# Both feed-forward layers of a two-layer encoder trunk as seven block products instead of eight

## The chip, the core and the metric

One core of one Trainium2 chip runs the whole program. The metric is the device time of the program in microseconds (us), as the median of several executions. All matrices are float32; the matrix products run on TensorE (PE) with both operands split into a rounded high part and a low remainder, VectorE is DVE, ScalarE is ACT, GpSimd is POOL, and SP issues the weight loads.

## What is computed

The trunk has 1024 features and 528 tokens (16 meta tokens ahead of 512). Layer 0 is a state-space mixer with a gated linear unit, layer 1 windowed attention; each is followed by a feed-forward layer. The change touches the two feed-forward layers, in layer 0 over 528 tokens and in layer 1 over the 512 real ones:

```python
D_FF = -(-8 * D_MODEL // (3 * 256)) * 256          # 2816
def rms_norm(x, g):
    return x * rsqrt(mean(x * x, axis=-1) + 1e-5) * g
def swiglu_ffn(h, w_gate, w_up, w_down):
    return (silu(h @ w_gate) * (h @ w_up)) @ w_down
h_res = h_res + swiglu_ffn(rms_norm(h_res, ln_ffn[i]), w_gate[i], w_up[i], w_down[i])
```

## The kernel before

Features lie on the 128 partitions, tokens along the free dimension. A matrix product is made in tiles: 128 contraction rows by 128 outputs of weights are the stationary operand, up to 512 tokens stream past them. For each tile there are three matmuls: high weights by high inputs, high by low, low by high (`product`, L1380). With 528 tokens each of these is two matmuls, of 256 and 272 columns, into two PSUM banks; with 512 tokens it is one.

Weights come in loads of 1024 rows by 256 outputs (1 MB) into one half of `raw`. A "quad" is four output blocks from two such loads. ScalarE rounds the weights of one output block, 128 partitions by 1024 elements, into `w_high` (`round_weights`, L587), VectorE subtracts them from the raw ones into `w_low` (`split_weights`, L945), and TensorE takes them. Two blocks are held at a time, so that the next is made while TensorE works on this one.

In the up part of a feed-forward layer there are 11 quads: two gate blocks, two up blocks. VectorE scales a gate block by the row of reciprocal root means (`rstd_row`, L1224), ScalarE applies silu (L819), GpSimd scales the gate once more for the up product (L562), VectorE multiplies (L1230), and ScalarE and VectorE split the result into `a_high` and `a_low` (L823, L1233). All 22 blocks of activations are kept. In the down part each pair of outputs takes 22 contraction blocks from four loads, and the result is added to `residual` (L1243). The next norm's inputs and squares (`updated`) are made right behind each addition.

The order on each engine is written out by hand and kept by semaphores: `w_rounded`, `w_split`, `w_used` for the weights, `pre_ready`, `gate_ready`, `up_taken`, `a_split`, `added` for the rest. An engine takes its instructions strictly in this order; one that waits holds up all behind it. The loads are issued by SP in their order, each as soon as its half of `raw` has been split.

## Time and profile before

| | us |
|---|---|
| median of 3 executions | 1177.77 |
| lowest, highest | 1177.47, 1181.88 |
| profiled execution, span | 1177.9 |
| TensorE busy | 1140.4 (97%) |
| VectorE busy | 553.8 (47%) |
| ScalarE busy | 412.4 (35%) |
| GpSimd busy | 174.8 (15%) |

The span runs from the first to the last instruction. An engine's busy time counts its instructions from start to end; a wait for a semaphore does not count. Instructions that follow one another without a wait overlap a little in these records, so the time between their starts is shorter than their length. Matmuls overlap more: what one costs is read from the length of an unbroken run and its count.

### The profile page before, as it was taken

What the parts mean: (1) busy time and instruction counts of PE and PEld (TensorE: products, weight loads), DVE (VectorE), ACT (ScalarE), POOL (GpSimd) and SP (SyncE); (2) the same over time, 40 slices, a digit from 0 to 9 for tenths busy, and PEclk for the clock granted to TensorE, in tenths of its full rate; (3) what the DMA queues carried; (4) which work ended last, traced back from release to release, by engine and by line L of the source; (5) the groups of instructions that cost most, each with busy time, mean ns of one, the idle gap of its engine ahead of it and who ended that gap; (6) DMA issues with size and microseconds to landing.
All of it is one profiled execution on the core that took longest, in us unless ns stands there. A gap on an engine that the chain in (4) does not pass through costs nothing.

```text
span 1177.9 us, 20443 instructions
## 1 busy us (share of the span) xinstructions
PE 1140.4 (97%) x8362; PEld 1025.8 (87%) x8362; DVE 553.8 (47%) x845; ACT 412.4 (35%) x701; POOL 174.8 (15%) x114
## 2 busy tenths in 40 slices
PE   5799999999999999999999899989999999999998
PEld 5688899999999999999999676678888888888887
DVE  7978444443344333444334355455443434434444
ACT  6823232332222222233323455443322223223332
POOL 4699000011111111100000000001111111110000
PEclk9999899999999999999999999999999999999999
DMA  7164333222323232222323211022333233223332
GB/s 141 24 163 111 87 109 108 72 89 91 98 80 100 78 107 71 76 83 91 98 81 126 72 37 42 32 72 72 108 107 99 79 107 107 75 73 97 98 98 94
DMA packets 119387, 104.63 MB, mean 89 GB/s; under 512 B 21868, under 2 KB 117216, under 8 KB 119008
## 3 DMA queue, kind: packets, MB, share of 16 engines
q1 hardware_dynamic: 110120, 99.85, 27.9%
q10 hardware_dynamic: 9216, 4.06, 1.5%
q8 instruction: 37, 0.61, 0.2%
q14 instruction: 14, 0.11, 0.0%
HBM read 98.11 MB, written 5.24 MB: 88 GB/s over the span
## 4 chain that ended last, share of the span: by engine, by line
PE 90%; DVE 4%; DMA 2%; ACT 1%; POOL 1%; issue 1%; SPq 0%; ACTq 0%; DVEq 0%; POOLq 0%
PE banks L1380 79%; PE banks L1520 1%; PE banks L1457 1%; PE banks L1510 1%; PE banks L1731 1%; PE banks L1734 1%; PE banks L1752 1%; PE banks L1721 1%; PE banks L1458 1%; DMA y_dram<-y_act 1%; PE banks L1746 1%; PE banks L1472 0%; POOL col_mag L499 0%; PE banks L1720 0%; ACTq L719 0%
## 5 line engine op out<-in xcount | busy, mean ns | idle before, releaser
L587 ACT CAST w_high<-raw 128x1024 fp32r<-128x1024 f32 x186 | 195.0, 1049 | 572.1 <-PE banks L1380 572.1
L945 DVE TENSOR_TENSOR w_low<-raw,w_high 128x1024 fp32r<-128x1024 f32 x186 | 228.2, 1228 | 208.3 <-ACT w_high L587 208.3
L1380 PE MATMUL banks<-x_high,w_high 128*128 128x512 f32 (+2 forms) x1184 | 321.0, 324 | 1.0 <-DVE x_low L1173 1.0
L1380 PE MATMUL banks<-x_high,w_low 128*128 128x512 f32 (+2 forms) x1184 | 318.5, 322 | 0.0
L1380 PE MATMUL banks<-x_low,w_high 128*128 128x512 f32 (+2 forms) x1184 | 317.7, 321 | 0.0
L1380 PEld LDWEIGHTS banks<-x_high,w_high 128*128 128x128 f32 x1184 | 198.9, 189 | 19.4 <-issue 2.2
L1380 PEld LDWEIGHTS banks<-x_low,w_high 128*128 128x128 f32 x1184 | 198.9, 188 | 16.1
L1380 PEld LDWEIGHTS banks<-x_high,w_low 128*128 128x128 f32 x1184 | 198.2, 188 | 16.8
L1380 PE MATMUL banks<-a_high,w_high 128*128 128x256 f32 (+2 forms) x533 | 141.2, 318 | 0.0
L1380 PE MATMUL banks<-a_low,w_high 128*128 128x256 f32 (+2 forms) x533 | 141.1, 318 | 0.0
L1380 PE MATMUL banks<-a_high,w_low 128*128 128x256 f32 (+2 forms) x533 | 141.1, 318 | 0.0
L562 POOL TENSOR_TENSOR gate<-gate,rstd_row 128x528 f32<-128x528 f32 (+1 forms) x44 | 79.3, 1802 | 389.9 <-ACT gate L819 389.9
L1380 PEld LDWEIGHTS banks<-a_low,w_high 128*128 128x128 f32 x533 | 89.3, 188 | 6.8
L1380 PEld LDWEIGHTS banks<-a_high,w_high 128*128 128x128 f32 x533 | 89.3, 188 | 6.7
L1380 PEld LDWEIGHTS banks<-a_high,w_low 128*128 128x128 f32 x533 | 89.2, 188 | 6.6
L1230 DVE TENSOR_TENSOR prod<-banks,gate 128x528 f32<-128x528 f32 (+1 forms) x44 | 30.8, 700 | 131.7 <-PE banks L1380 131.7
L1224 DVE TENSOR_TENSOR gate<-banks,rstd_row 128x528 f32<-128x528 f32 (+1 forms) x44 | 30.6, 699 | 127.8 <-PE banks L1380 120.0
L553 POOL TENSOR_TENSOR rstd<-mean_sq,neg_half 88x6 f32<-88x6 f32 (+1 forms) x3 | 3.7, 1225 | 447.8 <-DVE mean_sq L1201 447.8
L1380 PE MATMUL banks<-glu_high,w_high 128*128 128x256 f32 x224 | 47.6, 294 | 0.7 <-DVE glu_low L1124 0.7
L1380 PE MATMUL banks<-glu_low,w_high 128*128 128x256 f32 x224 | 46.7, 290 | 0.0
L1380 PE MATMUL banks<-glu_high,w_low 128*128 128x256 f32 x224 | 46.4, 289 | 0.0
L1380 PEld LDWEIGHTS banks<-glu_high,w_high 128*128 128x128 f32 x224 | 36.0, 193 | 1.5 <-DVE glu_low L1124 0.9
(288 smaller groups left out, 1249.3 us busy)
## 6 DMA issues: line engine op xcount, KB each, us to landing
raw<-in_ffn_w_gate SPq DMA_DIRECT2D x22, 1024.0 KB, 5.3
raw<-in_ffn_w_up SPq DMA_DIRECT2D x22, 1024.0 KB, 5.3
raw<-in_ffn_w_down SPq DMA_DIRECT2D x16, 768.0 KB, 4.4
raw<-in_ffn_w_down SPq DMA_DIRECT2D x16, 640.0 KB, 4.1
raw<-in_attn_w_qkv SPq DMA_DIRECT2D x6, 1024.0 KB, 5.0
k_toep<-k_dram SPq DMA_DIRECT2D x64, 64.0 KB, 2.6
raw<-in_ssm_w_glu_b SPq DMA_DIRECT2D x4, 1024.0 KB, 5.5
raw<-in_ssm_w_glu_a SPq DMA_DIRECT2D x4, 1024.0 KB, 5.8
```

The source lines that it names most:

```text
L562: nc.gpsimd.tensor_tensor(gate[:, j, a:e], gate[:, j, a:e], rstd_row[:, a:e], ALU.mult).then_inc(gate_scaled, 1)
L587: nc.scalar.copy(high[:, j], raw[:, slot, :, j * P:(j + 1) * P]).then_inc(w_rounded, 1)
L945: nc.vector.tensor_tensor(low[:, j], raw[:, slot, :, j * P:(j + 1) * P], high[:, j], ALU.subtract).then_inc(w_split, 1)
L1224: TT(tokens_of(gate[:, j], n), bank_view(2 * j, n), tokens_of(rstd_row[:], n), ALU.mult).then_inc(pre_ready, 1)
L1230: TT(tokens_of(prod[:, j], n), bank_view(4 + 2 * j, n), tokens_of(gate[:, j], n), ALU.mult).then_inc(up_taken, 1)
L1380: ins = nc.tensor.matmul(banks[:, bank + h, b0:b0 + cn], w[:, j, k, :], xx[:, first_k + k, c0 + base:c0 + base + cn], start=start and k == ...
L1457: nc.tensor.matmul(o, inj[:, r_, i].rearrange("p t q -> p (t q)"), ident[:], start=True, stop=False)
L1458: ins = nc.tensor.matmul(o, inj_t[:, r_, 1 - i].rearrange("p t q -> p (t q)"), (ident if i else neg_ident)[:], start=False, stop=True)
L1510: nc.tensor.matmul(banks[:, 6 + j, r_ * C:(r_ + 1) * C], k_toep[:, b % 2, 2 * r_ + j, :], u_state[:, b * GB + 2 * r_ + j, :], start=True, ...
L1520: ins = nc.tensor.matmul(banks[:, 6 + j, r_ * C + 1:(r_ + 1) * C], read[hs, b % 3, r_, i, 1:T + 1].rearrange("p t q -> p (t q)"), state[hs ...
L1721: ins = nc.tensor.matmul(o[:, META:], q, keys[:, first:first + BAND], start=True, stop=True)
L1731: nc.tensor.transpose(banks[0:w, 6, i * P:(i + 1) * P], prob_b[:, s % 2, i, 0:w], ident[:])
```

## The change

A unit is now 256 outputs by up to 8 contraction blocks. Output blocks and contraction blocks are taken in pairs and tokens in two halves (264 or 256 each), and the product of the resulting 2 by 2 blocks is formed by seven products instead of eight. In `unit_products` they are seven parts of 12 matmuls each (three for each of four pairs) with 264 or 256 columns.

The weights' side needs four sums of blocks per pair: GpSimd makes two at once (`sums13`) and one (`sum2`), VectorE one (`sum4`). Three raw blocks and the four sums are rounded by ScalarE in five instructions and split by VectorE in five (column: two raw blocks, 1024 elements; sums: 1024; s2, corner, s4: 512 each). Each of them is held once.

The inputs' side needs three blocks and four sums too. For the feed-forward input they are made once per layer (`pair_first`, `pair_second`), for the activations after each up unit (`up_products`, `split_acts`). On the outputs' side ScalarE copies three partial results out of PSUM (`copy_parts`, `copy_sum`), and VectorE puts three of the quarters together from them (`first_corner`, `last_corner`, `low_corner`); the fourth comes straight out of the last part. TensorE waits for copies and corners inside a unit, as four parts go through one bank.

Activations are kept for five pairs of blocks only, so the down part is cut into three stages (3, 4 and 4 pairs) that lie between the ups (4, 4 and 3 pairs of units); in each stage all four pairs of outputs are added to `residual`, scaled by `rstd_row`, since a gate is scaled once only and the second scaling of L562 is gone. The last stage also makes the next norm's inputs and squares. The attention layer's inputs have tensors of their own. The loops over units are written out on ScalarE, VectorE, GpSimd and SP. The very end of the program works on quarters (`last_quarter`) in place of two halves of the last product.

The core of the diff:

```diff
+STAGES = ((0, 3), (3, 7), (7, 11))
+SLOTS = 5
+UPS = ((0, 4), (4, 8), (8, 11))
...
+            def load_unit(layer, unit, src):
+                g = UNITS * layer + unit
+                if unit < 2:
+                    sp.wait_ge(w_split, 4 * (N_GLU if layer == 0 else QUAD_WO + 2) - 2 + 2 * unit)
+                else:
+                    sp.wait_ge(s13_made, g - 1)
+                    sp.wait_ge(s2_made, g - 1)
+                    sp.wait_ge(s4_made, g - 1)
+                    sp.wait_ge(t_split, 5 * (g - 2) + 4)
+                sp.dma_start(raw[:, g % 2, 0:2 * pairs_of(unit), :], src).then_inc(unit_loaded[g % 2], 16)
...
-                with pool.Fori(0, N_UP, 1) as i:
-                    for j in range(2):
-                        pool.wait_ge(gate_ready, 2 * i + (2 * it0 + j + 1))
-                        nc.gpsimd.tensor_tensor(gate[:, j, a:e], gate[:, j, a:e], rstd_row[:, a:e], ALU.mult).then_inc(gate_scaled, 1)
...
+            def sums13(g, kp):
+                pool.wait_ge(unit_loaded[g % 2], 16 * (g // 2 + 1))
+                if g >= 1:
+                    pool.wait_ge(t_split, 5 * (g - 1) + (5 if g % UNITS == 1 else 2))
+                w = blocks_of(g, kp)
+                nc.gpsimd.tensor_tensor(s13[:, 0:kp], w[:, :, 0::3, :], w[:, :, 1, :].unsqueeze(2).to_broadcast([P, kp, 2, P]),
+                                        ALU.add).then_inc(s13_made, 1)
+            def sum2(g, kp):
+                pool.wait_ge(s13_made, g + 1)
+                if g >= 1:
+                    pool.wait_ge(t_split, 5 * (g - 1) + 3)
+                    pool.wait_ge(s4_made, g)
+                nc.gpsimd.tensor_tensor(s24[:, 0, 0:kp], blocks_of(g, kp)[:, :, 0, :], s13[:, 0:kp, 1, :], ALU.add).then_inc(s2_made, 1)
...
+            def round_s2(g, kp):
+                if g % UNITS > 0:
+                    act.wait_ge(part_done, 7 * (g - 1) + 3)
+                act.wait_ge(s2_made, g + 1)
+                nc.scalar.copy(w2_high[:, 0, 0:kp, :], s24[:, 0, 0:kp, :]).then_inc(t_rounded, 1)
+            def round_column(g, kp):
+                if g % UNITS > 0:
+                    act.wait_ge(part_done, 7 * (g - 1) + 4)
+                act.wait_ge(unit_loaded[g % 2], 16 * (g // 2 + 1))
+                nc.scalar.copy(col_high(w_high, kp), blocks_of(g, kp)[:, :, 0::2, :]).then_inc(t_rounded, 1)
...
+                def round_acts(i):
+                    it, parity = N_UP * layer + i, (up_unit(i) + 1) % 2
+                    for m, (c, bank) in enumerate(((B11, X_BANK[parity]), (B22, V_BANK[parity]), (B21, W_BANK[parity]))):
+                        act.wait_ge(act_ready, 3 * it + m + 1)
+                        nc.scalar.copy(acts[:, i % SLOTS, c, :], bank_part(bank, n)).then_inc(act_rounded, 1)
+                def round_act_sums(i):
+                    nc.scalar.copy(acts[:, i % SLOTS, T1:, :], act_t[:, :, 0:h]).then_inc(act_rounded, 1)
...
+                def unit_behind_acts(unit, i):
+                    copy_parts(UNITS * layer + unit)
+                    round_acts(i)
+                    copy_sum(UNITS * layer + unit)
+                    round_act_sums(i)
+                    prepare(unit + 1)
+                def up_behind_gate(unit, i):
+                    copy_parts(UNITS * layer + unit)
+                    silu(i)
+                    copy_sum(UNITS * layer + unit)
+                    prepare(unit + 1)
...
+            def sum4(g, kp):
+                dve.wait_ge(s2_made, g + 1)
+                if g % UNITS > 0:
+                    dve.wait_ge(t_split, 5 * g)
+                TT(s24[:, 1, 0:kp], blocks_of(g, kp)[:, :, 2, :], s24[:, 0, 0:kp], ALU.add).then_inc(s4_made, 1)
...
+                def first_corner(g, out):
+                    dve.wait_ge(part_done, 7 * g + 4)
+                    dve.wait_ge(part_copied, 3 * g + 1)
+                    TT(out, bank_part(X_BANK[g % 2], n), copied_part(0, n), ALU.add).then_inc(c11_made, 1)
...
+                def gate_unit(i):
+                    g, kp = UNITS * layer + up_unit(i), pairs_of(up_unit(i) + 1)
+                    first_corner(g, gate_part(n, 0, 0))
...
+                    sum4(g + 1, kp)
+                    last_corner(g, gate_part(n, 1, 1))
...
+                    split_column(g + 1, kp)
+                    low_corner(g, gate_part(n, 1, 0))
+                    split_sums(g + 1, kp)
+                    split_s2(g + 1, kp)
...
+                    dve.wait_ge(part_done, 7 * g + 7)
+                    TT(gate_part(n, 0, 1), bank_part(Y_BANK[g % 2], n), rstd_part(n, 1), ALU.mult).then_inc(set_free, 1)
+                    split_corner(g + 1, kp)
+                    split_s4(g + 1, kp)
+                    dve.wait_ge(c21_made, g + 1)
+                    TT(gate_part(n, 0, 0), gate_part(n, 0, 0), rstd_part(n, 0), ALU.mult)
+                    TT(gate[:, 1, 0:n], gate[:, 1, 0:n], rstd_row[:, t0:L], ALU.mult).then_inc(gate_pre, 1)
+                def up_body(i):
+                    g, kp = UNITS * layer + up_unit(i) + 1, pairs_of(up_unit(i) + 2)
+                    first_corner(g, bank_part(X_BANK[g % 2], n))
+                    sum4(g + 1, kp)
+                    last_corner(g, bank_part(V_BANK[g % 2], n))
+                    split_column(g + 1, kp)
+                    low_corner(g, bank_part(W_BANK[g % 2], n))
+                    split_sums(g + 1, kp)
+                    split_s2(g + 1, kp)
+                    dve.wait_ge(part_done, 7 * g + 7)
+                    dve.wait_ge(gate_on, N_UP * layer + i + 1)
+                    TT(cross, bank_part(Y_BANK[g % 2], n), gate_part(n, 0, 1), ALU.mult)
+                def up_products(i):
+                    g, it = UNITS * layer + up_unit(i) + 1, N_UP * layer + i
+                    corner, low, far = (bank_part(b[g % 2], n) for b in (X_BANK, W_BANK, V_BANK))
+                    dve.wait_ge(c21_made, g + 1)
+                    TT(corner, corner, gate_part(n, 0, 0), ALU.mult)
+                    TT(low, low, gate_part(n, 1, 0), ALU.mult)
+                    mark(TT(far, far, gate_part(n, 1, 1), ALU.mult))
+                    dve.wait_ge(dve_step, steps[0])
+                    TT(act_t[:, 0, 0:h], corner, cross, ALU.subtract).then_inc(act_ready, 1)
+                    TT(act_t[:, 2, 0:h], cross, far, ALU.subtract)
+                    dve.wait_ge(act_ready, 3 * it + 1)
+                    STT(act_t[:, 1, 0:h], act_t[:, 0, 0:h], -1.0, far, ALU.mult, ALU.subtract).then_inc(act_ready, 1)
+                    dve.wait_ge(act_ready, 3 * it + 2)
+                    TT(act_t[:, 3, 0:h], low, act_t[:, 1, 0:h], ALU.add).then_inc(act_ready, 1)
+                def split_acts(i):
+                    g, it = UNITS * layer + up_unit(i) + 1, N_UP * layer + i
+                    for m, (c, bank) in enumerate(((B11, X_BANK[g % 2]), (B22, V_BANK[g % 2]), (B21, W_BANK[g % 2]))):
+                        dve.wait_ge(act_rounded, 4 * it + m + 1)
+                        TT(acts_low[:, i % SLOTS, c, :], bank_part(bank, n), acts[:, i % SLOTS, c, :],
+                           ALU.subtract).then_inc(act_split if c != B21 else set_free, 1)
+                    dve.wait_ge(act_rounded, 4 * it + 4)
+                    TT(acts_low[:, i % SLOTS, T1:, :], act_t[:, :, 0:h], acts[:, i % SLOTS, T1:, :], ALU.subtract).then_inc(act_split, 1)
...
+                    TT(gate_part(n, 0, 0), corner, rstd_part(n, 0), ALU.mult)
+                    TT(gate_part(n, 1, 0), low, rstd_part(n, 0), ALU.mult)
+                    TT(gate_part(n, 1, 1), far, rstd_part(n, 1), ALU.mult).then_inc(set_free, 1)
+                    if s > 0:
+                        dve.wait_ge(down_added, 2 * KB * layer + KB * s)
+                    dve.wait_ge(set_free, g + 1)
                     for j in range(2):
...
+                        TT(residual[:, 2 * o + j, t0:L], residual[:, 2 * o + j, t0:L], gate[:, j, 0:n],
+                           ALU.add).then_inc(down_added if s < len(STAGES) - 1 else added, 1)
...
+            def unit_products(g, parity, x, slots, n, first=0, need_b11=None, need_all=None, mean_at=None, spread_at=None):
+                y, w, v = Y_BANK[parity], W_BANK[parity], X_BANK[parity]
+                if first == 0:
+                    pe.wait_ge(set_free, g - 1)
+                pe.wait_ge(t_split, 5 * g + (4 if first == 1 else 1))
+                part(col, 0, x, slots, B11, y, n, start=True, need=need_b11)
...
+                pe.wait_ge(t_split, 5 * g + (5 if first == 1 else 2))
+                part(sums, 0, x, slots, T3, w, n, start=True, need=need_all)
+                pe.wait_ge(t_split, 5 * g + (5 if first == 1 else 3))
+                pe.wait_ge(part_copied, 3 * g + 1)
+                part(w2, 0, x, slots, T2, y, n)
+                part(col, 1, x, slots, B21, v, n, start=True)
...
+                pe.wait_ge(part_copied, 3 * g + 3)
+                part(sums, 1, x, slots, T1, y, n)
+                pe.wait_ge(t_split, 5 * g + (5 if first == 1 else 4))
+                part(w2, 1, x, slots, T4, w, n)
+                pe.wait_ge(t_split, 5 * g + 5)
+                pe.wait_ge(c22_made, g + 1)
+                part(w2, 2, x, slots, B22, y, n)
...
```

## Rows read from the trace of the kernel before

**Rows 1.** The page: busy times, TensorE's granted clock, L1380's group with idle time.
```profile
PE 1140.4 (97%) x8362; PEld 1025.8 (87%) x8362; DVE 553.8 (47%) x845; ACT 412.4 (35%) x701; POOL 174.8 (15%) x114
...
PEclk9999899999999999999999999999999999999999
...
L1380 PE MATMUL banks<-x_high,w_high 128*128 128x512 f32 (+2 forms) x1184 | 321.0, 324 | 1.0 <-DVE x_low L1173 1.0
```
**Rows 2.** The chain that ended last: start us, us, what.
```profile
247.76 380.39 PE banks L1380 x3120
...
819.41 348.45 PE banks L1380 x1551
```
**Rows 3.** Stages: length, busy us of each engine, clock, DMA.
```profile
core 0: us, PE busy (x) PEld busy (x) DVE busy (x) ACT busy (x) POOL busy (x), PEclk, DMA share, GB/s
238.64:495.00 256.36, 256.36 (x2112) 256.36 (x2113) 100.03 (x118) 71.80 (x90) 41.15 (x23) 1.00 0.27 87
495.00:628.00 133.00, 133.00 (x1090) 133.00 (x1089) 56.35 (x58) 43.59 (x48) 0.00 (x0) 1.00 0.30 96
...
655.00:770.00 115.00, 108.53 (x1054) 75.52 (x1054) 55.06 (x152) 59.02 (x213) 0.00 (x0) 0.99 0.11 38
```
**Rows 4.** Groups by line and shape, VectorE: busy us, mean ns, idle before.
```profile
L945 DVE TENSOR_TENSOR w_low<-raw,w_high 128x1024 fp32r<-128x1024 f32 x186 | 228.2, 1228 | 208.3 <-ACT w_high L587 208.3
L1230 DVE TENSOR_TENSOR prod<-banks,gate 128x528 f32<-128x528 f32 x22 | 15.6, 708 | 70.1 <-PE banks L1380 70.1
...
L1191 DVE TENSOR_TENSOR residual<-residual,prod 128x528 f32<-128x528 f32 x8 | 10.0, 1248 | 0.3
...
L1332 DVE TENSOR_TENSOR o_low<-banks,o_high 128x256 fp32r<-128x256 f32 x16 | 6.7, 419 | 4.4 <-ACT o_high L890 4.4
```
**Rows 5.** Timeline, VectorE, 71 to 74 us: start us, us, what.
```profile
71.99 0.70 DVE L1142 TENSOR_TENSOR zt<-banks,turn 128x520 f32<-128x520 f32 x1
72.61 0.70 DVE L1143 TENSOR_TENSOR banks<-banks,turn 128x520 f32<-128x520 f32 x1
73.34 0.43 DVE L1146 TENSOR_TENSOR state<-banks,zt 128x260 f32<-128x260 f32 x1
73.69 0.42 DVE L1147 TENSOR_TENSOR state<-banks,zt 128x260 f32<-128x260 f32 x1
```
**Rows 6.** Timeline, GpSimd, 66 to 72 us.
```profile
66.59 1.19 POOL L519 TENSOR_TENSOR turn<-turn,turn_t 128x512 f32<-128x512 f32 x1
...
71.62 2.37 POOL L534 TENSOR_TENSOR read<-read,read_t 128x1024 f32<-128x1024 f32 x1
```
**Rows 7.** Timeline, GpSimd and VectorE, around 112 and 251 us.
```profile
111.67 1.92 POOL L532 TENSOR_TENSOR read_t<-c_cross,power_im 128x1024 f32<-128x1024 f32 x1
...
111.86 2.30 DVE L1124 TENSOR_TENSOR glu_low<-y_feat,glu_high 128x528 fp32r<-128x528 f32 x1 [0.77 <-ACT glu_high L725]
...
250.43 1.33 POOL L562 TENSOR_TENSOR gate<-gate,rstd_row 128x528 f32<-128x528 f32 x1 [8.33 <-ACT gate L819]
251.91 2.11 POOL L562 TENSOR_TENSOR gate<-gate,rstd_row 128x528 f32<-128x528 f32 x1 [0.16 <-ACT gate L819]
...
251.33 1.51 DVE L945 TENSOR_TENSOR w_low<-raw,w_high 128x1024 fp32r<-128x1024 f32 x1 [1.57 <-ACT w_high L587]
```
**Rows 8.** Timeline, VectorE and GpSimd, 45 to 48 us.
```profile
45.04 1.15 DVE L1118 TENSOR_TENSOR d_diag<-d_diag,gain_diag 32x512 f32<-32x512 f32 x1
46.22 1.44 DVE L1119 TENSOR_TENSOR d_diag<-d_diag,diag_mask 32x512 f32<-32x512 f32 x1
...
45.60 1.52 POOL L518 TENSOR_TENSOR turn_t<-coarse_pair,fine_cross 128x512 f32<-128x512 f32 x1
```
**Rows 9.** Groups by line and shape, ScalarE.
```profile
L587 ACT CAST w_high<-raw 128x1024 fp32r<-128x1024 f32 x186 | 195.0, 1049 | 572.1 <-PE banks L1380 572.1
...
L819 ACT ACTIVATE gate<-gate 128x528 f32<-128x528 f32 x22 | 14.1, 640 | 0.0
...
L890 ACT CAST o_high<-banks 128x256 fp32r<-128x256 f32 x16 | 6.0, 375 | 2.2 <-PE banks L1752 2.2
```
**Rows 10.** The page: DMA issues, KB each, us to landing.
```profile
raw<-in_ffn_w_gate SPq DMA_DIRECT2D x22, 1024.0 KB, 5.3
```

More of the change, by code:

```diff
@@ L837, in feed_forward @@
                 if layer == 0:
-                    with act.Fori(0, N_DOWN, 1) as i:
-                        down(i, False)
-                else:
-                    with act.Fori(0, N_DOWN - 1, 1) as i:
-                        down(i, False)
-                    for off in range(6):
-                        round_weights(QUAD_DOWN[layer] + 2 * (N_DOWN - 1), 2 + off)
-                    updated(adds0 + KB - 2, KB - 2, n, gain)
-                    for h in range(2):
-                        r_h = half_tokens(h)
-                        act.wait_ge(added, adds0 + KB - 1 + h + 1)
-                        nc.scalar.activation(gate[:, 0, r_h], residual[:, KB - 1, r_h], ACT.Square).then_inc(squared, 1)
@@ L1618, in last_mean @@
                     nc.tensor.matmul(banks[:, MEAN_BANKS[h], t:t + 1], sq_sum[:, tokens], ones[:, 0:1], start=True, stop=False)
[L1619 removed]
+                    for j in range(2):
+                        ins = nc.tensor.matmul(banks[:, MEAN_BANKS[h], t:t + 1], last_sq[:, j, t * P:(t + 1) * P], ones[:, 0:1],
+                                               start=False, stop=j == 1)
                 ins.then_inc(mean_summed, 1)
@@ L1688, in _, with part @@
-            feed_forward(0, L, N_GLU, KB, 0, [(gate_ready, 2 * N_GLU - 1), (gate_ready, 2 * N_GLU)])
-            first_quad(QUAD_KV, 1, L, [(added, 2 * KB - 1), (added, 2 * KB)], None)
+            col = (col_high(w_high, KP), col_high(w_low, KP))
+            sums = (sum_high(w_high, KP), sum_high(w_low, KP))
+            w2 = tuple(w[:].rearrange("p s k c -> p k s c") for w in (w2_high, w2_low))
+            def part(w, i, x, slots, c, bank, n, start=False, need=None):
+                for m, slot in enumerate(slots):
+                    if need is not None:
+                        need(m)
+                    for a, b in ((0, 0), (0, 1), (1, 0)):
+                        ins = nc.tensor.matmul(bank_part(bank, n), w[a][:, m, i, :], x[b][:, slot, c, :],
+                                               start=start and m == 0 and a == b, stop=m == len(slots) - 1 and a == 1,
+                                               skip_group_check=not start)
+                ins.then_inc(part_done, 1)
```

695 lines of the change are left out of this document (487 added, 208 removed).

## Prediction

> **What bounds the kernel now.** I read the page first: TensorE is busy for 97% of the span, VectorE for 47%, and TensorE's clock is granted in full in nearly every slice [rows 1]. The chain of waits says where: each feed-forward layer is one unbroken TensorE run of L1380, of which 380.39 us in layer 0 and 348.45 us in layer 1 stand in one piece [rows 2]. So TensorE alone bounds both layers. The stage table shows what lies beside it: in layer 0's up part VectorE works 100.03 us of 256.36 and GpSimd 41.15; in its down part VectorE works 56.35 of 133 and GpSimd nothing [rows 3].
>
> TensorE's price per matmul: 380.39/3120 = 0.1219 us for halves of 256 and 272 columns. In layer 1, 348.45 us hold 1551 matmuls, 30 of them short; a full 512-column one comes to 0.2268. The slope between the two (0.423 ns a column) gives 0.1186 for 256 columns.
>
> **TensorE's term.** A pair of output blocks (256 outputs) over 8 contraction blocks took 96 half matmuls in layer 0 and 48 full ones in layer 1. As a unit of seven parts it takes 7 x 4 x 3 = 84 short ones. A layer has 22 up units of 84, 4 down units of 63 and 8 of 84: 2772. Before: 3168 x 0.1219 = 386.2 and 1584 x 0.2268 = 359.2. After: 337.9 and 328.8. TensorE's own saving is 48.3 + 30.4 = 79 us. A part lasts 1.46 us, a unit 10.24; a gate-and-up pair of units may take 20.5 us, where it took 23.4 and 21.8.
>
> The Trainium skill ("TensorE: Matmul & The Clock Gate", "Wait — 56ns, not 53.3ns?") states columns over 2.4 GHz plus about 2.5 ns a matmul; by it the layer-1 saving would be 39 us. The rows have 13 ns on top at both sizes, and the sum goes by them.
>
> **VectorE's term.** Single prices [rows 4]: 1.23 us for 1024 elements, 0.71 for 528, 0.42 for 256, 1.25 for the strided addition to the residual. Queued behind one another, instructions start 0.62 us apart at 520 elements and 0.35 at 260 [rows 5], so I take 0.09 off each: 1.14 (1024), 1.17 (1056), 0.62 (528), 0.60 (512), 0.35 (264). Weights of a unit: two splits of 1024, three of 512 and the sum of 512, 4.68 us. The gate unit adds three corners, the tail and two rstd products: 2.35. The up unit adds three corners, four products, four sums of activations, three small splits and one of 1056: 6.6 with its waits on itself. Pair: 9.36 + 2.35 + 6.6 = 18.3 us, against 8 splits and 6 small ones before. That is already 89% of 20.5.
>
> **The collision.** GpSimd now sums weights: 1024 elements, 2.37 us, then 512, 1.19 us [rows 6], once per unit (at least 1.92 and half of that, as L532 in [rows 7]; that end would take 1.3 us off a pair, 0.6 off a down unit, some 44 us in all). The trace shows what happens when such an instruction meets a VectorE one that reads two SBUF tensors. A split of 528 elements, 0.71 us by itself, took 2.30 when it was issued 0.19 us into a GpSimd instruction of 1.92, and ended 0.57 us after that one's recorded end; the weight split took 1.51 instead of 1.23 behind L562, and the next L562, caught behind it, took 2.11 instead of 1.33 [rows 7]. One has the memory path for its whole instruction, and the other stands still. VectorE instructions with one operand in PSUM are not hurt (L1142 and L1143 ran at 0.70 [rows 5] inside the 2.37 us of GpSimd's L534 [rows 6]). All six weight instructions of a unit read two SBUF tensors.
>
> GpSimd's first sum for unit g+1 waits for the split of the sums of g, since s13 exists once. VectorE then goes: split of s2, tail or cross (PSUM), corner split, s4 split. The sum starts under the PSUM instruction, so the corner split stands 2.37 - 0.35 = 2.02 us. Then GpSimd has s2 queued. Between the two VectorE splits it either gets in or not. In [rows 8] each side got in after one instruction of the other: L518, queued back to back behind L517, let L1118 through first (1.52 us, where 512 elements take 1.19), and then ran while L1119 stood (1.44). I take that it gets in: another 1.18 us. Per unit 3.2 us, per pair 6.4. The Trainium skill ("SBUF — State Buffer", "Who interferes with whom") says that issue order decides who blocks; by it GpSimd's sum, issued first, goes ahead of the second split, which gives the same 1.18.
>
> **One pair, step by step** (us; gate unit starts on TensorE at 0; VectorE has just split the sums at -0.3). Split s2 0.3, cross 0.65, GpSimd's sum 0.3 to 2.67, corner 3.27, GpSimd 4.45, s4 split 5.05, three products 6.1, activation sums 6.55 to 7.7. ScalarE rounds activations ahead of copy_sum and in order, at 0.38 for 264 elements [rows 9]: 7.0, 7.75, 8.2, copy_sum 8.5. TensorE's fifth part, due at 5.85, waits for it: 2.75 us idle. ScalarE's 1056 elements end at 9.5, VectorE's split of them at 10.75, first corner 11.1, sum4 11.7, last corner 12.05; only then may part seven start: 13.6. Meanwhile s2 and column are rounded by 11.0; column split 13.2, low corner 13.55, sums split 14.7, s2 15.3. In the up unit: GpSimd 15.3 to 17.67, corner 18.27, GpSimd 19.45, s4 20.05, rstd products 21.05, silu on ScalarE 22.2, copy_sum behind it 22.6; the fifth part waits 3.1 us and ends at 24.1, last corner 24.45, column 25.6, low corner 25.95, sums split 27.1. From -0.3 to 27.1: 27.4 us a pair in layer 0, and 27.1 in layer 1, where small instructions have 256 elements. The chain goes round through VectorE (24.7 with the blocks) plus 2.7 us in which it waits for ScalarE and TensorE.
>
> **Down units.** VectorE: 4.68 for weights, four small PSUM instructions 1.4, three products 1.15, two additions to the residual 1.24: 8.47, plus 3.2 blocked: 11.7 against TensorE's 10.24. With three contraction pairs 7.41 + 2.3 = 9.7 against 7.68. The last three have four instructions of 528 more, 2.5 us each. Layer 0: 8 x 11.7 + 4 x 9.7 + 7.5 = 139.9 where 1056 x 0.1219 = 128.7 stood. Layer 1: 137.2 for 528 x 0.2268 = 119.7.
>
> **Ends.** Before, TensorE waited 1.0 us in all for its inputs [rows 1]. Now the last pair of inputs needs 6.8 us of work (product 0.7, addition 1.25, 1.14, three sums of 264, splits of 528 and 1056, and ScalarE's roundings between) for 2.6 us of matmuls that need nothing of it, and VectorE waits for the spread norm in the first gate unit: 4 us a layer. Before the last down stage the newest activations are 3.8 us late, twice; 2 us at the end. Together 18. Below nothing: no reason, as each is added; above: 30.
> Transfers: 1 MB lands in 5.3 us [rows 10] and is issued a whole unit (over 10 us) before it is summed, so they stay hidden. The 44 products of L562 that leave GpSimd had cost the path nothing. In the attention layer the added splits for WO's inputs lie under TensorE's 5.4 us per output; 0, up to 3.
>
> **Sum.** Up, layer 0: 11 x 27.4 - 257.5 = +43.9. Down +11.2. Up, layer 1: 11 x 27.1 - 239.4 = +58.7. Down +17.5. Ends +18. In all +149.3 on the profiled execution's 1177.9 us, which stands 0.1 above the median of 1177.77: 1327 us.
>
> **Rivals.** (a) VectorE keeps the path while its splits follow one another. GpSimd's second sum then lies beside the PSUM products; the same walk gives 25.0 and 24.7 a pair, 10.55 and 8.85 a down unit: +17.5 - 1.4 + 32.3 + 5 + 18 = +71.4, 1249 us. For it: the splits are queued with no gap; [rows 8] have a small gap. (b) Only the first sum costs, and the waits for ScalarE vanish because TensorE runs ahead: 18.3 + 4.0 = 22.3 a pair; layer 0 up -12, layer 1 up +3, down +4, ends +18 give 1191. Against it: silu stands before copy_sum in ScalarE's order. (c) Faster: the sums do not hold the path against the splits, because they read strided or broadcast views or fall where VectorE rests. Then the walk gives s4 split 1.85, copy_sum 5.3, ahead of the 5.85, and pairs of 20.8 and 20.6: -28.7 - 12.8, down -13 - 7, ends +15: 1131 us. It turns where VectorE is blocked for less than 46.5/22 = 2.1 us a pair more than that. For it: VectorE rests for 61% of the up part now [rows 3]. Against it: [rows 7], where L532 reads a broadcast view and blocked all the same. (d) TensorE's clock falls to 1.2 GHz in the gaps. In attention, where 6.5 us of 115 are gaps, the clock stayed at 0.99 [rows 3]; my gaps are near 3 us. A pair's parts would take 41 us, 13.6 over the forecast; in one pair of three that is +100, 1427 us.
>
> **Numbers.** 1327: 0.40 (its own range 1283 to 1345); (a) 0.25; (b) 0.13; (c) 0.17; (d) 0.05. About 0.5% is what a measurement of this kernel tells from no change. Faster by more: (c) and a little of (b), 0.19. Within: 0.04. Slower: 0.77. The range runs from 1180 to 1350.
>
> **What would show it.** The weight splits should last over 1.23 and 0.69 us beside GpSimd, the corner split near 2.6; VectorE busy above 90% in the up parts, TensorE idle before the fifth part, released by ScalarE's copy_sum (after silu in up units), and before the seventh by last_corner; pairs of 27 us. Pairs of 20.5 to 21 with splits at their old lengths would make the prediction wrong.

## The result, and the profile after

The changed kernel takes 1345.86 us (median of 4 runs, 1340.26 to 1349.11) where the kernel before takes 1179.44 on the same chip (4 runs, 1177.47 to 1181.88): 1.1415 times as long, 95% interval 1.1377 to 1.1454. Its profiled execution spans 1347.3 us. The forecast was 1327. The time is 19 us above it: just past the 1345 at which the range of the forecast's main case ends, and inside the stated range of 1180 to 1350.

The page of the changed kernel: busy times, the granted clock, and the chain of waits by engine. They answer to [rows 1]. (The digits of PEclk are tenths of the full clock in 40 equal slices of the span.)
```profile
PE 1151.9 (85%) x9147; PEld 1081.5 (80%) x9147; DVE 1062.5 (79%) x1671; ACT 613.1 (46%) x1138; POOL 381.7 (28%) x206
...
PEclk9999899888999999997989998989888888898897
...
DVE 47%; PE 36%; issue 9%; ACT 4%; DMA 2%; SPq 1%; POOL 1%; ACTq 0%; DVEq 0%; POOLq 0%
```
VectorE went from 553.8 to 1062.5 us and holds the largest part of the chain. TensorE is idle for 195 us of the span, and its busy time did not fall although it has an eighth less to multiply in both layers: a part of it runs at half clock (mean granted clock of the run 0.93).

Stages of the changed kernel: first the up parts and down parts of layer 0, the WO stage, and the last up pairs of layer 1 (us, busy us of each engine, clock, DMA). They answer to [rows 3].
```profile
400.00:492.00 92.00, 77.08 (x585) 75.57 (x583) 82.69 (x113) 42.08 (x69) 30.34 (x14) 0.94 0.25 79
492.00:565.00 73.00, 64.40 (x504) 63.15 (x504) 69.41 (x94) 32.87 (x53) 26.05 (x12) 0.98 0.27 85
836.00:890.00 54.00, 45.74 (x200) 37.98 (x201) 42.30 (x57) 29.30 (x43) 6.54 (x3) 0.88 0.24 78
1053.00:1137.00 84.00, 69.44 (x507) 68.03 (x506) 72.50 (x102) 37.92 (x63) 26.05 (x12) 0.90 0.25 80
```
VectorE is busy for 90% of the up part of layer 0, where TensorE has 84%.

What TensorE waited for in the changed kernel: line, releaser, us in total, times, longest.
```profile
PE banks L2162 <- ACT parts L1000: 97.8, 42, 2.9
PE banks L2162 <- DVE banks L1569: 23.2, 16, 2.6
PE banks L2162 <- DVE a_low L1636: 14.2, 2, 7.1
PE banks L2162 <- DVE xs_low L1470: 8.5, 2, 4.3
```
L1000 is ScalarE's copy_sum, which the fifth part needs, and L1569 is last_corner, which the seventh needs. TensorE's idle time rose from 37.5 to 195.4 us; the first row alone is 62% of the rise.

VectorE's weight instructions and GpSimd's two sums in the changed kernel, by shape (busy us, mean ns). L1498 splits the corner block, L1503 s4, L1493 s2; L653 sums 1024 elements, L662 512.
```profile
L1498 DVE TENSOR_TENSOR w_low<-raw,w_high 128x512 fp32r<-128x512 f32 x60 | 141.3, 2355 | 0.0
L1503 DVE TENSOR_TENSOR w_low<-s,w_high 128x512 fp32r<-128x512 f32 x60 | 101.5, 1691 | 0.2
L1488 DVE TENSOR_TENSOR w_low<-s,w_high 128x1024 fp32r<-128x1024 f32 x60 | 73.0, 1216 | 0.0
L1493 DVE TENSOR_TENSOR w_low<-s,w_high 128x512 fp32r<-128x512 f32 x60 | 41.1, 684 | 0.0
```
```profile
L653 POOL TENSOR_TENSOR s<-raw 128x1024 f32<-128x1024 f32 x60 | 163.0, 2716 | 780.6 <-DVE w_low L1488 516.3 <-DMA raw<-in_ffn_w_gate 264.3
L662 POOL TENSOR_TENSOR s<-raw,s 128x512 f32<-128x512 f32 x60 | 96.6, 1610 | 4.6
```
Three splits are of one size, 512 elements: 0.68 us where GpSimd rests, 2.36 and 1.69 where it works.

One down unit on the timeline of the changed kernel, VectorE and then GpSimd (start us, us).
```profile
393.33 0.69 DVE L1493 TENSOR_TENSOR w_low<-s,w_high 128x512 fp32r<-128x512 f32 x1
393.94 0.43 DVE L1659 TENSOR_TENSOR gate<-banks,rstd_row 128x264 f32<-128x264 f32 x1
394.28 2.54 DVE L1498 TENSOR_TENSOR w_low<-raw,w_high 128x512 fp32r<-128x512 f32 x1
396.74 1.77 DVE L1503 TENSOR_TENSOR w_low<-s,w_high 128x512 fp32r<-128x512 f32 x1
398.44 0.42 DVE L1646 TENSOR_TENSOR gate<-banks,rstd_row 128x264 f32<-128x264 f32 x1
```
```profile
393.56 2.71 POOL L653 TENSOR_TENSOR s<-raw 128x1024 f32<-128x1024 f32 x1 [6.83 <-DVE w_low L1488]
396.35 1.62 POOL L662 TENSOR_TENSOR s<-raw,s 128x512 f32<-128x512 f32 x1
```
GpSimd starts at 393.56. L1659, with an operand in PSUM, passes in 0.43. L1498 stands until GpSimd's sum is through and then runs for its 0.6; meanwhile GpSimd has issued L662, which stands behind L1498, and L1503 stands behind L662. The engines take turns, one whole instruction each.

### The profile page after: what moved, and what is told of

Same layout as the page of the kernel before. It is cut to its first block, busy times and chain, and to the rows that moved or that the text cites. A ratio compares the mean times of both kernels' runs of the same rounds, so it can differ in the third digit from the quotient of the medians.

```text
span 1347.3 us, 23762 instructions
## 1 busy us (share of the span) xinstructions
PE 1151.9 (85%) x9147; PEld 1081.5 (80%) x9147; DVE 1062.5 (79%) x1671; ACT 613.1 (46%) x1138; POOL 381.7 (28%) x206
## 4 chain that ended last, share of the span: by engine, by line
DVE 47%; PE 36%; issue 9%; ACT 4%; DMA 2%; SPq 1%; POOL 1%; ACTq 0%; DVEq 0%; POOLq 0%
PE banks L2162 13%; PE banks L1883 13%; DVE w_low L1498 8%; DVE w_low L1503 8%; DVE w_low L1488 5%; DVE w_low L1483 3%; DVE w_low L1493 3%; DVE s L1478 1%; PE banks L2023 1%; ACT parts L1000 1%; DVE gate L1599 1%; DVE residual L1653 1%; DVE banks L1575 1%; PE banks L1960 1%; PE banks L2013 1%
## 5 line engine op out<-in xcount | busy, mean ns | idle before, releaser
L2162 PE MATMUL banks<-xs_high,w_high 128*128 128x264 f32 (+1 forms) x1232 | 375.2, 305 | 104.9 <-ACT parts L1000 86.5
L653 POOL TENSOR_TENSOR s<-raw 128x1024 f32<-128x1024 f32 (+1 forms) x68 | 179.5, 2640 | 847.9 <-DVE w_low L1488 583.7
L2162 PE MATMUL banks<-xs_low,w_high 128*128 128x264 f32 (+1 forms) x1232 | 368.3, 299 | 0.0
L2162 PE MATMUL banks<-xs_high,w_low 128*128 128x264 f32 (+1 forms) x1232 | 368.0, 299 | 0.0
L2162 PEld LDWEIGHTS banks<-xs_high,w_high 128*128 128x128 f32 x1232 | 254.0, 206 | 115.4 <-ACT parts L1000 94.3
L2162 PEld LDWEIGHTS banks<-xs_low,w_high 128*128 128x128 f32 x1232 | 254.1, 206 | 0.0
L2162 PEld LDWEIGHTS banks<-xs_high,w_low 128*128 128x128 f32 x1232 | 253.5, 206 | 0.0
L2162 PE MATMUL banks<-a_high,w_high 128*128 128x264 f32 (+1 forms) x616 | 184.1, 299 | 50.0 <-DVE banks L1569 23.2
L2162 PE MATMUL banks<-a_high,w_low 128*128 128x264 f32 (+1 forms) x616 | 180.8, 293 | 0.0
L2162 PE MATMUL banks<-a_low,w_high 128*128 128x264 f32 (+1 forms) x616 | 180.7, 293 | 0.0
L2162 PEld LDWEIGHTS banks<-a_high,w_high 128*128 128x128 f32 x616 | 123.2, 200 | 55.4 <-DVE banks L1569 27.1
L1498 DVE TENSOR_TENSOR w_low<-raw,w_high 128x512 fp32r<-128x512 f32 (+1 forms) x68 | 157.3, 2314 | 0.0
L1503 DVE TENSOR_TENSOR w_low<-s,w_high 128x512 fp32r<-128x512 f32 (+1 forms) x68 | 113.0, 1661 | 0.2
L662 POOL TENSOR_TENSOR s<-raw,s 128x512 f32<-128x512 f32 (+1 forms) x68 | 106.6, 1567 | 5.2
L1219 DVE TENSOR_TENSOR w_low<-raw,w_high 128x1024 fp32r<-128x1024 f32 x34 | 43.6, 1286 | 37.8 <-ACT w_high L694 37.8
L940 ACT CAST w_high<-raw 128x1024 fp32r<-128x1024 f32 (+1 forms) x68 | 69.7, 1024 | 5.4 <-PE banks L2162 3.5
```

The costliest lines, as they stand in the source:

```text
L653: nc.gpsimd.tensor_tensor(s13[:, 0:kp], w[:, :, 0::3, :], w[:, :, 1, :].unsqueeze(2).to_broadcast([P, kp, 2, P]), ALU.add).then_inc(s13_ma ...
L662: nc.gpsimd.tensor_tensor(s24[:, 0, 0:kp], blocks_of(g, kp)[:, :, 0, :], s13[:, 0:kp, 1, :], ALU.add).then_inc(s2_made, 1)
L940: nc.scalar.copy(col_high(w_high, kp), blocks_of(g, kp)[:, :, 0::2, :]).then_inc(t_rounded, 1)
L1219: nc.vector.tensor_tensor(low[:, j], raw[:, slot, :, j * P:(j + 1) * P], high[:, j], ALU.subtract).then_inc(w_split, 1)
L1498: TT(w2_low[:, 1, 0:kp, :], blocks_of(g, kp)[:, :, 3, :], w2_high[:, 1, 0:kp, :], ALU.subtract).then_inc(t_split, 1)
L1503: TT(w2_low[:, 2, 0:kp, :], s24[:, 1, 0:kp], w2_high[:, 2, 0:kp, :], ALU.subtract).then_inc(t_split, 1)
```

## Where the 169.4 us went

The norm's mean is summed once before each layer and at the end; between the starts of these matmuls the profiled executions have (us):

| | before | changed | difference |
|---|---|---|---|
| to the first mean | 239.5 | 248.4 | +8.9 |
| layer 0 | 388.5 | 443.5 | +55.0 |
| attention with WO | 184.0 | 198.7 | +14.7 |
| layer 1 | 355.7 | 441.6 | +85.9 |
| from the last mean | 10.2 | 15.1 | +4.9 |

## Experiments

Each ran beside the kernel before on one chip, and its ratio is to that. The edits are shown shortened, `-` against the changed kernel and `+` for the run. The first question is whether GpSimd's reads are the cause or only stand beside it.

**No sums read.**
```
-  tensor_tensor(s13, w[:, :, 0::3, :], w[:, :, 1, :], ADD).then_inc(s13_made, 1)
+  memset(s13, 0.02).then_inc(s13_made, 1)
-  tensor_tensor(s24[:, 0], w[:, :, 0, :], s13[:, :, 1, :], ADD).then_inc(s2_made, 1)
+  memset(s24[:, 0], 0.02).then_inc(s2_made, 1)
```


> Left out: GpSimd's sums of weight blocks; it writes constants of the same size in their place, with the same waits. Theory (GpSimd and VectorE shut each other out when both read SBUF): the corner split falls from 2.36 to 0.69 us and the s4 split from 1.69 to 0.69, pairs of units from 27-28 to about 21 us, down units from 11.4 to 10.3, 1131 to 1165 us in all, faster than before the change. Rival A (VectorE's own 33 instructions a pair bind): 68 x 0.7 us at most, 1300. Rival B (ScalarE's order, the late copy_sum, binds): TensorE keeps waiting for copy_sum, above 1290.

Measured 1158.43 us, 0.9829 times before (0.979 to 0.9868), inside the theory's range.

Only the second sum as a constant:

> Left out: GpSimd's second sum (s2) alone, constants in its place. Theory (each side gets in after one instruction of the other): the corner split stays at 2.36, the s4 split falls to 0.69; 68 x 1.0 = 68 us and a little of the clock, 1265 to 1280 us. Rival (the s4 split is long for another reason, such as its own operands): it stays at 1.69 and the time near 1346.

Measured 1254.92 us, 1.0629 (1.0585 to 1.0673), 10 us below the theory's range: the kernel got back 91 us, more than the 68 us of the holds. The mean granted clock rose from 0.93 to 0.96, which fits but was not taken apart. The same two VectorE groups, in the kernel without either read and in the one without the second:
```profile
L1497 DVE TENSOR_TENSOR w_low<-raw,w_high 128x512 fp32r<-128x512 f32 x60 | 40.9, 682 | 0.0
L1502 DVE TENSOR_TENSOR w_low<-s,w_high 128x512 fp32r<-128x512 f32 x60 | 41.1, 685 | 0.2
```
```profile
L1498 DVE TENSOR_TENSOR w_low<-raw,w_high 128x512 fp32r<-128x512 f32 x60 | 141.2, 2354 | 0.0
L1503 DVE TENSOR_TENSOR w_low<-s,w_high 128x512 fp32r<-128x512 f32 x60 | 40.8, 679 | 0.2
```
Each sum stretches one split, its own: without the second, L1503 is back at 0.68 and L1498 stays at 2.35. Of the changed kernel's 1345.9 us the second sum's reads cost 90.9 when they were taken out first, and the first's another 96.5. Without them the scheme is 1.7% faster than before. Memsets of the same sizes on GpSimd held nothing up.

**What the hold reaches.** Over the 60 large and 8 small units VectorE stands for 179 us (60 x 2.68 + 8 x 2.34), about the 187 us that the reads cost. But which waiting instruction carries it to TensorE? The forecast named copy_sum behind silu. Moving it alone:
```
   copy_parts(g)
+  copy_sum(g)
   silu(i)          # and round_acts(i) in the gate unit
-  copy_sum(g)
```


> ScalarE copies the third partial result (copy_sum) ahead of silu and ahead of rounding the activations. Theory (the chain runs through VectorE, which waits 2.1 us a pair for part five of the up unit, the rest of TensorE's wait is slack): 22 x 2.1 to 3 us, 1280 to 1300 us, TensorE's wait for copy_sum gone, its clock nearly full. Rival B (ScalarE's order is the main cost): the whole 5 us a pair goes, 1235. Rival C (VectorE has no slack there): 1340.

Measured 1307.13 us, 1.1074 (1.1034 to 1.1114): 39 us back, 7 us short of the theory's range and far from both rivals. TensorE's longest waits in it:
```profile
PE banks L2162 <- DVE gate L1569: 65.1, 21, 4.2
PE banks L2162 <- DVE banks L1569: 32.7, 16, 3.8
```
The wait for copy_sum is gone, and last_corner, the next thing on the held VectorE, is late in its place.

Then VectorE's order instead: the instructions with a PSUM operand ahead of the two splits that are caught.
```
-  split_corner(g + 1); split_s4(g + 1)
   up_products(i)            # in down units: the three rstd products
+  split_corner(g + 1); split_s4(g + 1)
   split_acts(i)
```


> VectorE takes its PSUM instructions (three products and four activation sums in up units, three products in down units) ahead of the corner and s4 splits; same instructions. Theory (exclusion): GpSimd's sums lie beside the PSUM instructions, block per up unit 0.6 instead of 3.2 us, per down unit 2.2 instead of 3.2, gate unit as it is; 22 x 2.6 + 24 x 1.0 = 81, 1255 to 1275 us. Rival A (VectorE's own work binds): no change in its sum, 1340 or more.

Measured 1244.56 us, 1.0549 (1.051 to 1.0587): 101 us back, 10 more than the theory's range allowed. The same work, VectorE's groups:
```profile
L1498 DVE TENSOR_TENSOR w_low<-raw,w_high 128x512 fp32r<-128x512 f32 x60 | 102.4, 1706 | 0.0
L1503 DVE TENSOR_TENSOR w_low<-s,w_high 128x512 fp32r<-128x512 f32 x60 | 79.7, 1329 | 0.2
```
While GpSimd sums, VectorE now does what GpSimd cannot stop. A pair in layer 0 takes 23.78 us instead of 27.1.

Both edits together:

> Both edits together: VectorE's PSUM instructions ahead of the corner and s4 splits, and ScalarE's copy_sum ahead of silu and of rounding the activations. Theory (what is left in a pair is VectorE's sum, 2.9 us of block in the gate unit and one wait of 2.27 us for part five): that wait goes, pairs from 23.8 to 21.5 us, 1244 - 22 x 2.3 = 1190 to 1196 us, still at or over the kernel before. Rival B (copy_sum matters only where VectorE is late, so the two edits save the same time): 1235 to 1245.

Measured 1210.77 us, 1.0265 (1.0242 to 1.0288), between the two theories: 34 us from copy_sum's place, where I had expected about 50. The gate unit still ran its splits first, since its corners lay in SBUF.

So the gate unit's corners were left in PSUM as well, and scaled from there ahead of the splits:
```
-  first_corner(g, gate_part(n, 0, 0)); ...; last_corner(g, gate_part(n, 1, 1))
+  first_corner(g, corner); ...; last_corner(g, far)      # PSUM banks
+  TT(gate_part(n, 0, 0), corner, rstd_part(n, 0), MULT)  # and the two others
   split_corner(g + 1); split_s4(g + 1)
```


> As the run before it, and in gate units too the corners are made in PSUM and scaled out of it (four PSUM instructions) ahead of the corner and s4 splits. Theory: GpSimd's first sum lies beside them for 1.4 us, its block on the corner split falls from 1.85 to 0.9; pairs reach TensorE's 20.5 to 21 us; 1190 - 22 x 0.8 = 1165 to 1178 us, about the kernel before or a little faster. Rival (VectorE's own sum is by now the bound): no change, 1190.

Measured 1182.16 us (12 runs), 1.0021 (1.0003 to 1.004): 29 us back and level with the kernel before, 4 us above the theory's range. In layer 0's first gate unit this kernel lets the spread of the norm overwrite one quarter before it is scaled; the instructions are the same in number and length. The pair takes 21.17 us in layer 0 and 20.77 in layer 1. Two units of its timeline, VectorE and GpSimd:
```profile
395.70 1.52 DVE L1498 TENSOR_TENSOR w_low<-raw,w_high 128x512 fp32r<-128x512 f32 x1
397.15 1.78 DVE L1503 TENSOR_TENSOR w_low<-s,w_high 128x512 fp32r<-128x512 f32 x1
406.87 1.28 DVE L1498 TENSOR_TENSOR w_low<-raw,w_high 128x512 fp32r<-128x512 f32 x1
408.07 0.68 DVE L1503 TENSOR_TENSOR w_low<-s,w_high 128x512 fp32r<-128x512 f32 x1
```
```profile
393.96 2.71 POOL L653 TENSOR_TENSOR s<-raw 128x1024 f32<-128x1024 f32 x1 [7.54 <-DVE w_low L1488]
396.75 1.63 POOL L662 TENSOR_TENSOR s<-raw,s 128x512 f32<-128x512 f32 x1
403.51 2.72 POOL L653 TENSOR_TENSOR s<-raw 128x1024 f32<-128x1024 f32 x1 [5.13 <-DVE w_low L1488]
406.31 1.29 POOL L662 TENSOR_TENSOR s<-raw,s 128x512 f32<-128x512 f32 x1
```
In the gate unit (first of each) four PSUM instructions cover the first sum but for 0.8 us, and the second still catches L1503. In the up unit eight cover the first sum whole, and only the end of the second costs 0.6.

**Is the sum cheaper on VectorE?** In the changed kernel, with nothing else moved, all sums on VectorE:
```
-  gpsimd.tensor_tensor(s13, ...); gpsimd.tensor_tensor(s24[:, 0], ...)
+  vector.tensor_tensor(s13, ...); vector.tensor_tensor(s24[:, 0], ...)
```


> The changed kernel with all of GpSimd's sums made by VectorE (1024 and 512 elements, 1.75 us a unit), in the old order. Theory (exclusion): VectorE gains 3.2 us of block a unit less 1.85: pairs 27.4 - 2.8, down units 10.3: 1346 - 62 - 28 = 1245 to 1265 us. Rival A (VectorE's own instructions bind and the long splits are their recorded wait only): 68 x 1.75 us more, 1440.

Measured 1243.14 us, 1.0536 (1.0512 to 1.056), 103 us back, 2 us more than the expectation's range. VectorE does the two sums in 1.22 and 0.69 us, 1.9 a unit, less than the 2.7 that it stood still for GpSimd's. And with the good order (the kernel of the run with all corners in PSUM, its overwritten quarter included), only the second sum moved to VectorE:

> As e7, but the second sum (s2, 512 elements) is made by VectorE and no longer queued by GpSimd. Theory: 0.7 us of VectorE work a unit against 1.1 us of block in gate and down units and none in up units; where TensorE bounds nothing moves: within 10 us of e7. If VectorE is the bound in up units, up to 15 us slower.

Measured 1191.41 us, 1.0103 (1.0083 to 1.0124), 9 us more than with GpSimd's, which fits the theory and its alternative alike. Once the order hides most of the hold, 0.6 us more of VectorE's own work in each unit costs more than it gives back.

**A version that beats both.** At 20.77 us a pair, TensorE's matmuls (84 x 2 x 0.1193 = 20.04 us) nearly fill it. The trace of the kernel with all corners in PSUM shows what is left: in each pair 0.47 us for last_corner behind sum4, 4.8 us for the last activations twice, 4.3 us in the first unit of each layer. TensorE's waits in it:
```profile
PE banks L2170 <- DVE banks L1569: 23.2, 32, 1.5
PE banks L2170 <- DVE a_low L1638: 9.6, 2, 4.8
PE banks L2170 <- DVE xs_low L1470: 8.6, 2, 4.3
```
The edit, on top of the ones before:
```
   first_corner(g, corner)
-  sum4(g + 1)
   last_corner(g, far)
+  sum4(g + 1)
...
   up_products(i)
+  if i == N_UP - 1: split_acts(i)      # newest activations before the next weights
   split_corner(g); split_s4(g)
...
+  # first down unit of the last stage: parts 1, 2 and 4 over the older pairs, then the newest
+  # first unit of a layer: part 4 over three pairs ahead of part 2
+  # first gate unit: far = gate_part(n, 1, 1), as in the changed kernel
+  if unit == 1: pool.wait_ge(xs_split, 3 * KP * (layer + 1))   # before sums13
```


> The kernel e7_all_psum with its remaining TensorE waits shortened, all inside the same scheme: in the gate unit VectorE makes last_corner ahead of sum4; in the last stage the last activation sums are split ahead of the corner and s4 splits, and TensorE runs the first, second and fourth parts of the down unit over the older pairs before it waits for the newest; in the first unit of a layer the fourth part runs over the first three pairs ahead of the second part; GpSimd's sums for unit 1 wait until the last input pair is split; in the last down unit last_corner comes ahead of the norm's work; and the first gate unit keeps its fourth quarter in SBUF, as in the changed kernel, so that the spread of the norm does not overwrite it. Theory (TensorE is the bound of the pair now, 20.04 us of a 20.77 us pair in layer 1, and what is left over before is these waits): the 0.47 us wait of each of 22 pairs goes (10 us), the 4.8 us activation wait falls to about 1 in both layers (7.5), the 4.3 us wait at the two first units to about 2 (4), and a little of the clock comes back: 1157 to 1168 us. Rival (VectorE, busy 98% of a pair in e7, is as much a bound, so that a wait removed comes back at the next instruction): 1174 to 1183 us.

Measured 1164.51 us (6 runs, 1161.02 to 1167.85; inside the theory's range) against 1176.6 of before (11 runs), 0.9875 (0.9843 to 0.9908): 1.25% faster than the kernel before, with nothing left out. The first row of its page, and two stretches of its up parts (one pair of layer 0 with 1 us beside it; two pairs of layer 1):
```profile
PE 1093.6 (94%) x9147; PEld 1028.0 (88%) x9147; DVE 959.8 (82%) x1693; ACT 605.1 (52%) x1138; POOL 375.2 (32%) x206
```
```profile
394.00:415.90 21.90, 21.89 (x179) 21.57 (x178) 21.61 (x38) 12.85 (x22) 9.14 (x5) 1.00 0.30 96
948.50:989.50 41.00, 40.92 (x339) 40.36 (x338) 40.79 (x70) 24.56 (x43) 16.73 (x9) 1.00 0.32 103
```
TensorE has no gap in the pairs any more and VectorE has hardly one either.

Is anything of the hold left? The same kernel without the reads:

> The kernel e10_mended with GpSimd's two sums replaced by constants written to the same places at the same point (so the four sums of weight blocks are wrong; the instruction counts of the other engines stay). Theory (in e10 the hold of VectorE by GpSimd no longer reaches TensorE): within 6 us of e10. Rival (the hold still costs some tenths of a microsecond a unit, as splits are still stretched from 0.68 to 1.3 to 1.8 us on VectorE that is 98% busy): 10 to 20 us below e10.

Measured 1149.31 us, 0.9763 (0.9722 to 0.9804): 15 us less, inside what the rival said. So 187 us of hold have become 15. Nearly all of them are in the down units, and none in the pairs, most of which take 20.9 and 20.5 us with and without the reads. In layer 0, down units of three contraction pairs take 8.3 us, and without the reads 7.3 to 7.6; the last of them 10.0 against 8.3; and two of the last stage 12.8 each against 12.3 and 10.9.

By the same intervals as in the table, now between the VectorE instructions that take the mean, the mended kernel has 364.0 us in layer 0 (before 388.5), 192.5 in attention (183.9) and 351.0 in layer 1 (355.7). A pair saves 2.5 us in layer 0 (23.4 to 20.9) and only 1.3 in layer 1 (21.8 to 20.5), whose full 512-column matmuls cost less per column. Neither layer reaches the 48 and 30 us of TensorE's term: in the last stage two of four down units still take 12.8 and 12.2 us, where TensorE alone needs 10.2 and 10.0, and the last activations and the first unit still make it wait. A kernel with the scheme in layer 0 alone would keep that layer's gain and leave attention's extra 8.6 us out: 1176.6 - 24.5 + 4.7 (its later first mean) is 1157 us, an estimate; it was not built, and some 3 us come on top if the low clock at the start of the attention layer (below) comes with layer 0's change.

## Why the prediction was right, and where it was off

*TensorE's term* held. Matmuls of 256 columns follow one another every 0.119 us; a pair in the mended kernel takes 20.50 us in layer 1 and 20.87 in layer 0, where the forecast gave TensorE's floor as 20.5 in layer 0. The forecast's 13 ns on top of each matmul decided this term: by the rule of the Trainium skill that it set aside ("TensorE: Matmul & The Clock Gate", "Wait — 56ns, not 53.3ns?"), 256 columns would take about 0.109 us, an estimate from its figures. The trace does not agree: 0.119.

*VectorE's term* held, with one wrong reading that carries no weight: a pair before had 4 splits and 6 small instructions (118 in 11 pairs [rows 3]), not 8 and 6. VectorE is busy for 90% of layer 0's up part and for 86% of layer 1's, where the forecast asked for above 90.

*The collision* held in kind and nearly in size: a corner split "near 2.6" took 2.54 in the down unit shown and 2.36 in the mean; the s4 split was held for 1.0 us (1.691 - 0.684) where 1.18 was forecast. In all 2.7 a unit in the mean and 3.0 in most units of four pairs, not 3.2. The alternation, which the forecast had to assume from one pair of rows [rows 8], is in nearly every unit. The rule of the Trainium skill ("SBUF — State Buffer", "Who interferes with whom") that issue order decides gave the same number, and the timeline agrees with it: L662 was issued before L1503 and went first.

*The walk through a pair* gave 27.4 and 27.1 us; starts of the gate unit's last rstd product (L1599) lie 27.1 apart in layer 0 and 28.2, 26.9 and 28.4 in the layer 1 pairs from 903.88 us. Of the two waits that the forecast named, the fifth part's for copy_sum is in nearly every unit of a pair: 2.5 to 2.9 us in the gate unit (forecast 2.75) and 1.8 to 1.9 in the up unit (forecast 3.1). The seventh part's for last_corner is hardly in the pairs (five times, 1.2 us at most); its 16 others, up to 2.6 us, lie in the down units, for which the forecast had summed VectorE only. The third experiment adds what the walk implied and did not say: in a chain that goes round through the held engine, taking out the instruction that TensorE waits for brings only the next one forward.

*Down units*: forecast 11.7 and 9.7, measured 11.47 (layer 0) and 11.37 (layer 1) with four pairs and 9.5 and 9.4 with three.

*Layer 0* was to lose 55.1 us in its pairs and down units and 3.8 at the late activations, and lost 55.0. *Layer 1* was to lose 76.2 + 3.8 = 80.0 and lost 85.9. Together 140.9 where 138.9 were forecast. That it comes so near is in part luck: the late activations cost 7.1 us each time, not 3.8, so that the pairs and down units cost 126.7 us where 131.3 were forecast, and within these layer 0 came out below and layer 1 above.

*The clock*, rival (d), fell in both layers. Seven-microsecond pieces of layer 1 in the changed kernel, and two of its gaps (start of the first matmul after the gap, in brackets its length):
```profile
1053.00:1060.00 7.00, 5.06 (x30) 4.85 (x30) 3.73 (x8) 4.18 (x6) 0.00 (x0) 0.77 0.42 144
1060.00:1067.00 7.00, 7.00 (x59) 6.89 (x57) 7.00 (x9) 1.64 (x4) 4.33 (x2) 0.98 0.15 28
1067.00:1074.00 7.00, 4.47 (x25) 4.38 (x25) 6.27 (x13) 4.80 (x8) 0.00 (x0) 0.76 0.35 122
1074.00:1081.00 7.00, 7.00 (x62) 7.00 (x60) 6.89 (x8) 1.99 (x4) 4.34 (x2) 1.00 0.04 8
```
```profile
1069.62 0.39 PE L2162 MATMUL banks<-xs_high,w_high 128*128 128x256 f32 x1 [2.53 <-ACT parts L1000]
...
1097.95 0.58 PE L2162 MATMUL banks<-xs_high,w_high 128*128 128x256 f32 x1 [2.86 <-ACT parts L1000]
```
After a gap the clock stands at 1.2 GHz for a part of the piece, and then at 2.4 again. In the first piece 30 matmuls kept TensorE busy for 5.06 us, where at 0.1193 they take 3.6: some 1.5 us at a gap. The forecast gave this rival one chance in twenty and priced it at 13.6 us a pair, for a whole pair at half clock. The mechanism came in most up pairs (their clock is 0.90 to 0.94 in the stages above) at some 1.5 us a gap. In layer 0 it came behind the gate unit's gap only: from 452 to 456 us, behind 2.84 us, the clock was 0.58, and from 440 to 444, behind 1.82 us, 1.00. In layer 1 it also came behind an up unit's gap of 1.89 us (0.64 from 1083.2 to 1088). Measured pairs of 26.9 to 28.4 us against the walk's 27.1 suggest that half of it or less reached the time; no run separates the clock from the waits. The reason that the forecast gave against this rival was a mean that hid the fall. In the attention layer before there is one long gap. It, and the seven microseconds around it:
```profile
674.88 0.63 PE L1731 MATMUL banks<-ident,prob_b 128*64 128x128 f32 x4 [3.05 <-DVE prob_m L1327]
```
```profile
672.00:679.00 7.00, 4.12 (x18) 3.06 (x19) 2.15 (x9) 4.00 (x21) 0.00 (x0) 0.76 0.01 2
```
There the clock is 0.76; over the 115 us of the stage that leaves the 0.99 of [rows 3].

**The mis-sized term is the attention layer**, where the forecast said "the added splits for WO's inputs lie under TensorE's 5.4 us per output; 0, up to 3". Measured +14.7. The WO stage (836 to 890 in the stages above) has VectorE busy for 42.30 us of 54; before it had
```profile
770.00:812.00 42.00, 40.91 (x181) 33.53 (x180) 25.74 (x32) 17.55 (x24) 0.00 (x0) 1.00 0.27 84
```
in this stage. The working looked at one output, and not at what follows the last one: the last pair of inputs goes through ScalarE and VectorE in turn with unit 0's weights between, and GpSimd's sum for unit 1 falls among them. TensorE's gaps there, and what stood in VectorE:
```profile
876.78 0.36 PE L2162 MATMUL banks<-xs_high,w_high 128*128 128x256 f32 x1 [1.60 <-issue]
879.85 0.39 PE L2162 MATMUL banks<-xs_high,w_high 128*128 128x256 f32 x1 [1.41 <-DVE w_low L1488]
885.43 0.58 PE L2162 MATMUL banks<-xs_high,w_high 128*128 128x256 f32 x1 [4.25 <-DVE xs_low L1470]
```
```profile
880.16 2.47 DVE L1463 TENSOR_TENSOR x_t<-x_pair 128x256 f32<-128x256 f32 x1
```
L1463 takes 0.42 by itself; here it stood behind the L653 that began at 879.94. The run without GpSimd's reads says how much is which. From the last matmuls of the last attention block to the mean, the kernel before takes 44.5 us, the changed one 56.3 and the one without reads 52.6: 8 us of the 14.7 are the preparation itself, and nearly 4 go with the reads. The other 3 are lost ahead of it, at the start of the attention layer, to the clock. It was at 1.00 there before, and in the changed kernel:
```profile
692.00:703.00 11.00, 11.00 (x74) 11.00 (x72) 3.27 (x11) 1.04 (x1) 1.59 (x2) 0.71 0.01 2
```
The gaps ahead of it were 1.48 and 0.30 us. The kernel without reads has the same two gaps there and kept 1.00.

With the start (+8.9) and the end (+4.9) the work outside the two layers cost 28.5 us, where the forecast had 10.4 of its ends and nothing for attention. These 18 us and the 2 inside the layers are the 20 by which the profiled execution exceeds the sum.

*The rivals.* (a), VectorE keeps the path against the second sum, was given 1249 us; the kernel whose second sum reads nothing takes 1254.9. Its condition was false and its working good, but the nearness is partly luck: the two layers cost 54.8 us in that kernel where the working gave 61.0, and attention added 12.2 which it had at nothing. (c), no hold at all, was given 1131 us; the kernel without reads takes 1158.4. Of the 27 us between, 9 are attention; its layer 0 pair took 21.18 us where the working gave 20.8, and the rest was not taken apart. (b) fell twice: the wait for copy_sum did not vanish, and the second sum costs too.

## What to carry to other kernels

Before giving GpSimd a sum of two SBUF tensors, look at what VectorE does in the next few microseconds: if it reads two SBUF tensors, it stands for what is left of the sum (here 1.7 and 1.0 us in the mean), and two sums may cost more than doing them on VectorE (2.7 us of standing against 1.9 of work). An instruction with an operand in PSUM passed (0.43 us beside the sum); put such instructions beside the sum, which here was worth 101 us by reordering alone. And when a block scheme saves an eighth of the bound engine's work, count first what it adds to the engine that was idle, because that engine becomes the one whose order decides.
